# Gate projections one channel chunk later, and score merging ahead of the last step's normalisation, in a hybrid attention and convolution block

## What was changed

In `conv_order` the B groups of a channel chunk follow the C and H groups of the next chunk, and the last chunk's B groups stand alone at the end. The order in which the weights are placed in the ring is changed to match. In VectorE's program a slot begins with `merged` of step a, and `probabilities` of step a-1 come behind it. No instruction is added or removed.

```diff
--- before.py
+++ after.py
@@ -266,10 +266,12 @@
         def conv_order(u):
 
             groups = []
-            for cc in range(8):
-                for t in range(len(CT[u])):
-                    groups += [("C", cc, t), ("H", cc, t)]
-                groups += [("B", cc, t) for t in range(len(BT[u]))]
+            for cc in range(9):
+                if cc < 8:
+                    for t in range(len(CT[u])):
+                        groups += [("C", cc, t), ("H", cc, t)]
+                if cc:
+                    groups += [("B", cc - 1, t) for t in range(len(BT[u]))]
             nslots = len(STEPS[u]) + 3
             order, s = [], 0
             for g, item in enumerate(groups):
@@ -341,9 +343,12 @@
             place((u, "v"), win_d[1], [KC, 128], 1, (u, "v", len(VG[u]) - 1))
             for j in range(8):
                 place((u, "q", j), win_d[2 + j], [KC, 128], 1, (u, "q", j, len(QT[u]) - 1))
-            for cc in range(8):
-                for k, name in enumerate(("C", "H", "B")):
-                    place((u, name, cc), win_d[10 + 3 * cc + k], [KC, 128], 1, (u, name, cc, len(CT[u]) - 1))
+            for cc in range(9):
+                if cc < 8:
+                    for k, name in enumerate(("C", "H")):
+                        place((u, name, cc), win_d[10 + 3 * cc + k], [KC, 128], 1, (u, name, cc, len(CT[u]) - 1))
+                if cc:
+                    place((u, "B", cc - 1), win_d[9 + 3 * cc], [KC, 128], 1, (u, "B", cc - 1, len(BT[u]) - 1))
             for n in range(ND):
                 place((u, "wo", n), wout_d[n], [KC, NW], 2, (u, "wo", n, NB - 1))
             for q in range(FQ):
@@ -795,10 +800,10 @@
                 ns = len(STEPS[u])
                 for kind, a, t in conv_order(u):
                     if kind == "slot":
+                        if a < ns:
+                            merged(u, a)
                         if 0 <= a - 1 < ns:
                             probabilities(u, a - 1)
-                        if a < ns:
-                            merged(u, a)
                         if 0 <= a - 2 < ns:
                             split(u, a - 2)
                     elif kind == "H":
```

## The computation

```python
# reference, cut: one layer, p = x @ W_in split into [q | k | v | B | C | h]
proj = einsum("bsd,de->bse", x, w_in)
q, k, v, gate_b, gate_c, h = split(proj)
q, k = rope(q), rope(k)                       # 16 query heads, 2 KV heads of 64
attn = sliding_window_gqa(q, k, v, sinks)     # window 128, softmax with a sink per head
conv = gate_b * causal_depthwise_conv(gate_c * h, short_conv_w)   # 3 taps, 1024 channels
x = layer_norm(alpha * x + concat(attn, conv) @ w_out, ln1_g, ln1_b)
u = causal_depthwise_conv(x @ ffn_w_up, ffn_conv_w)
a, g = split(u)
x = layer_norm(alpha * x + (silu(a) * g) @ ffn_w_down, ln2_g, ln2_b)
```

## Baseline

| what | value |
|---|---|
| time, median of 3 runs | 2994.81 us (2994.32 to 3438.87) |
| profiled execution, its own time | 2998.12 us |
| profiled execution, span of the slowest core | 2996.6 us (cores 2978.6 to 2996.6) |
| TensorE matmul busy | 2713.3 us, 91% |
| VectorE busy | 1527.2 us, 51% |
| ScalarE busy | 730.5 us, 24% |
| GpSimd busy | 412.5 us, 14% |
| chain of waits that ended last | PE 79%, DVE 7%, issue 4%, DMA 4%, ACT 4%, POOL 1% |
| granted TensorE clock, mean of the slowest core | 0.963 of full speed |

### Its profile

How to read it: one execution, slowest core, us unless ns; L and a number is a source line. 1 busy time by engine, 2 the same in 40 slices (tenths; PEclk the granted TensorE clock), 3 DMA queues, 4 the chain that set the end, 5 groups by cost and what they waited for, 6 DMA issues and landing times.

```text
span 2996.6 us, 54792 instructions; the slowest of 8 cores (2978.6 to 2996.6 us)
## 1 busy us (share of the span) xinstructions
PE 2713.3 (91%) x20544; PEld 1922.8 (64%) x20544; DVE 1527.2 (51%) x2720; ACT 730.5 (24%) x1682; POOL 412.5 (14%) x427
## 2 busy tenths in 40 slices
PE   2978897699999999999869889969999999999994
PEld 2645576467866866866744334856687687687674
DVE  0466645265355355355654665444544544544566
ACT  1633303422022022022135332043202201201212
POOL 2300002310010010010153000041001001001005
PEclk9998999899999999999989999989999999999997
DMA  9522270443443543443766223616345344435332
GB/s 173 91 48 43 43 170 15 85 85 63 86 82 56 96 71 64 86 85 58 123 184 119 47 46 62 151 20 122 62 82 86 67 73 85 71 69 94 67 69 113
DMA packets 73235, 248.19 MB, mean 83 GB/s; under 512 B 7314, under 2 KB 23826, under 8 KB 67858
## 3 DMA queue, kind: packets, MB, share of 16 engines
q0 software_dynamic: 51728, 199.95, 39.3%
q1 hardware_dynamic: 21252, 44.74, 4.4%
HBM read 427.81 MB, written 16.78 MB: 148 GB/s over the span
## 4 chain that ended last, share of the span: by engine, by line
PE 79%; DVE 7%; issue 4%; DMA 4%; ACT 4%; POOL 1%; DVEq 0%; POOLq 0%; ACTq 0%
PE ps L384 52%; PE ps L530 16%; PE ps L498 6%; PE ps L520 2%; ACT arena L556 2%; DMA arena<-x 2%; POOL arena L939 1%; DVE arena L769 1%; DVE arena L719 1%; DVE arena L891 1%; DVE ps L717 1%; DVE arena L739 1%; DMA arena<-w_down 1%; DVE arena L817 1%; DMA arena<-w_out 1%
## 5 line engine op out<-in xcount | busy, mean ns | idle before, releaser
L384 PE MATMUL ps<-arena 128*128 128x342 bf16 (+3 forms) x11088 | 1734.4, 318 | 116.2 <-DMA arena<-x 55.3
L384 PEld LDWEIGHTS ps<-arena 128*128 128x128 bf16 x11088 | 1077.2, 98 | 753.9 <-issue 146.2
L530 PE MATMUL ps<-arena 128*128 128x256 bf16 x4928 | 547.2, 275 | 22.4 <-DMA arena<-w_down 14.9
L603 ACT ACTIVATE arena<-ps 128x342 f32<-128x342 f32 x528 | 238.8, 453 | 1248.2 <-PE ps L384 1248.1
L530 PEld LDWEIGHTS ps<-arena 128*128 128x128 bf16 x4928 | 483.3, 98 | 85.9 <-issue 26.1
L866 DVE TENSOR_SCALAR arena<-arena 128x1024 f32<-128x1024 f32 x176 | 132.0, 750 | 568.4 <-ACT arena L603 567.8
L891 DVE TENSOR_TENSOR arena<-arena,ps 128x256 f32<-128x256 f32 x384 | 157.4, 417 | 209.1 <-PE ps L530 194.5
L498 PE MATMUL ps<-arena 128*128 128x256 bf16 (+1 forms) x2176 | 251.6, 280 | 11.1 <-DMA arena<-w_out 9.0
L498 PEld LDWEIGHTS ps<-arena 128*128 128x128 bf16 (+1 forms) x2176 | 214.8, 99 | 45.9 <-issue 14.5
L919 POOL DMA_DIRECT2D arena<-w_up x176 | 116.3, 664 | 909.1 <-PE ps L384 701.2
L872 DVE SCALAR_TENSOR_TENSOR arena<-arena 128x1024 f32<-128x1024 f32 x176 | 226.0, 1284 | 19.2 <-DVE arena L869 0.9
(11 more groups left out here) (73 smaller groups left out, 1266.1 us busy)
## 6 DMA issues: line engine op xcount, KB each, us to landing
arena<-w_up POOLq DMA_DIRECT2D x176, 512.0 KB, 6.8
arena<-w_down POOLq DMA_DIRECT2D x64, 704.0 KB, 6.4
arena<-w_in POOLq DMA_DIRECT2D x68, 512.0 KB, 6.3
arena<-xtm SPq DMA_DIRECT2D x16, 1024.0 KB, 22.3
arena<-w_out POOLq DMA_DIRECT2D x16, 1024.0 KB, 9.7
out<-arena SPq DMA_DIRECT2D x16, 1024.0 KB, 4.0
arena<-ln SPq DMA_DIRECT2D x8, 1024.0 KB, 16.9
arena<-x POOLq DMA_DIRECT2D x8, 577.0 KB, 34.9
```

Source lines behind the costliest of these rows:

```text
L384: ins = pe.matmul(ps[:, b, 0:n], w[:, kc, :], src[:, kc, t0:t0 + n], start=(kc == 0), stop=(kc == KC - 1))
L530: ins = pe.matmul(ps[:, b, 0:NW], hT[cq][:, r * 128:(r + 1) * 128], w[:, cq, :], start=(cq == 0), stop=(cq == CQ - 1))
L603: act.activation(out=ubuf[:, 2 * (ch % 2) + h, t0:t0 + n], in_=ps[:, b, 0:n], func=AF.Copy).then_inc(free[b], 1)
```

## A guess before measuring

The prediction took TensorE to set the pace in the mixed stages, idling until ScalarE's exponentials free the banks. Gains of 28 - 3 + 1 + 5 = 31 us gave about 2964 us, range 2944 to 2984.

## Timing with the edit

Change in run time: -1.3%.

The changed kernel took 2956.36 us in the median (2953.84 to 2957.93) against 2994.57 us before. The ratio is 0.9867, with a 95% interval of 0.9848 to 0.9887, so about 38 us less.

What follows compares the result with a forecast made beforehand.

Steps and rivals of the forecast that it cites:

- The loop and its size: Mixed stages: normalisation, 1.19 us per slot, leaves the scores-merge-exponentials loop; 31 waits give back 0.9 us each, 28 us.
- Long gaps behind the convolution's taps: Mixed stages: TensorE's 4.24 us wait behind the two taps should become about 3 us, not vanish.
- The cost of the later normalisation: Mixed stages: normalised probabilities and masking end later, about when TensorE reaches transposes and weighted values; 3 us taken off.
- The clock term: Mixed stages: matmuls ran slowly after a long wait (306 against 151 ns); shorter waits give back 5 us.
- The later B groups: Convolution in the mixed stages: moving them changes little; the last chunk ends with its taps long done, perhaps 1 us.
- The forecast risk: Mixed stages: later masking holds TensorE in most of 68 steps, costing 34 us; 3000 us or slightly more, no separate chance.

## Afterwards

### Why the prediction was right

The main cause: in each attention step VectorE's normalisation of the last step's probabilities (`probabilities`) stood ahead of the merge of this step's scores (`merged`), inside a loop on which TensorE waited. The scores of a step could only be written when ScalarE's exponentials of the step before had freed their PSUM banks, and those exponentials waited for VectorE's merge. With VectorE's merge moved ahead of the normalisation and nothing else changed, the two mixed stages, in which convolution and attention run side by side, fell from 500.8 to 464.2 us on one core each (in the mean of eight cores from 500.5 to 464.1), and the time to 0.9883 of before (0.9828 to 0.9939). With the B groups alone moved behind the next chunk, the time was 1.001 (0.9968 to 1.0052) and the stages 497.3 us in the mean. The whole change gave 0.9867, that is 2994.57 to 2956.36 us, with the stages at 460.5 us.

- **The loop and its size held.** The forecast took 31 waits of TensorE, 2.0 us each (its reading began a little late in unit 0 and missed one of 3.94 us), and let every one give back 0.9 us of the 1.19 us that the normalisation occupies, 28 us in all. TensorE's wait for the exponentials fell from 66.2 to 37.3 us, by 29 us, and its idle time in the stages by 27.8. The run with the merge alone moved leaves every slot in its place, so single waits can be compared: the total fell by 26.4 us (66.2 to 39.8), 0.85 a wait. In unit 1 the long waits shrank by the normalisation's length (5.21 to 4.01, 5.27 to 4.07 us). In unit 0 six shrank by more, 1.4 to 1.8 us (6.94 to 5.20, 4.24 to 2.70), which the forecast had not allowed for; most short ones vanished, and two of 0.8 us stayed as they were. So the 0.9 us is right as a mean and not for every wait.
- **Length in the loop is what counts.** This was tested in both directions. Behind the second tap of a chunk of the convolution in unit 1, TensorE's gap was 4.0 to 4.1 us with nothing ahead of the merge and 5.2 to 5.3 with the normalisation. With VectorE's masking of the transposed probabilities (`split`) ahead of it instead, the gap was 4.74 us and the stages took 488.1 us; with both ahead, 5.88 us and 525.0 us, and the time was 1.0102 of before. In all of these VectorE executes the same instructions.
- **Long gaps behind the convolution's taps stay.** The forecast said that 4.24 us would become about 3 and not vanish, because VectorE works in order and the taps (its two products of 1.3 us over a whole chunk) are ahead of the merge either way. With the merge alone moved that gap was 2.70 us. With the whole change such gaps remain (five of 3.9 to 5.0 us on core 7, where there were ten of 3.2 to 6.9) and make up 21 of the 37 us still waited. The Trainium skill says the same of the engine's order: "Perfetto Trace Analysis", section "Tensor Engine Instruction (MATMUL, LD_WEIGHTS)", calls VectorE and ScalarE strict first in, first out. The trace of the kernel before agrees: in one slot the normalisation began at 1664.40 us, as the tap ended, and the merge at 1665.60, 1.20 us later, only when the normalisation was through.
- **The cost of the later normalisation was taken too high.** The forecast subtracted 3 us for transposes and weighted values that would wait for it. In one slot of the changed kernel, normalisation and masking ended at 1666.15 us, while the scores began at 1666.00 and the transposes at 1666.40. With the merge alone moved, TensorE's waits for the masking were 2.5 us in two times, as before (2.6 us): the later normalisation cost nothing that can be seen. With the whole change they are 3.5 us in two times, now ahead of the transposes. That one comes with the B groups: with these alone moved there was one such wait too, of 3.7 us.
- **The clock term was mis-sized.** The forecast counted 5 us for slow running behind long gaps. TensorE's busy time in the stages fell by 12.5 us for the same matmuls (429.9 to 417.4 us), with the granted clock up from 0.93 and 0.94 to 0.96 and 0.98 of full speed; with the merge ahead alone it fell by 10.6 us. This is the larger part of the miss of 8 us (2964 forecast, 2956 measured). No run varied the clock by itself, so that the shorter gaps raise it is read from rows and not shown. From the changed kernel to the kernel before, busy time rises with idle time over the orders tried (417.4 us at 43.1 idle, 425.5 at 62.6, 429.9 at 70.9). Beyond that it hardly does: with both normalisation and masking ahead of the merge, 23.7 us more idle time went with 0.5 us more busy time (94.6 and 430.4).
- **The later B groups: about 1 us was given, 3 to 4 us are seen.** In the mean of eight cores they took 3.8 us off the stages when added to the merge ahead (464.1 to 460.3), and 3.2 us when alone (500.5 to 497.3). In the ratios of the times this can't be told from zero.
- **The forecast risk did not come.** The forecast's way to the other side was that the masking, behind merge and normalisation, would hold TensorE in most of 68 steps; it holds it in two, as often as before.

The terms as measured on core 7: 29 us of loop waits, less 1 for the transposes' wait, and 12.5 of busy time, with the B groups' 3 to 4 us inside these, make the 40.3 us of stage time to within rounding; 38.2 us arrive in the median. The terms that were off all erred to one side (gains taken too low, the one cost too high), so the hit does not rest on terms that cancelled.

### What to carry to other kernels

- When two engines hand a small set of buffers back and forth, write down the loop that frees a buffer, and put whatever feeds it first in each engine's program. Work whose reader comes a stage later can fill the time while the other engine runs its part; here 1.19 us out of the loop was worth 36.6 us over 68 steps, without one instruction less.
- Count each wait by the smaller of its length and the time removed, not by the number of steps: over the 31 waits that gives 27.5 us, and 26.4 were measured with the merge alone moved, while 68 steps of 1.19 us would have promised 81 us.
- Busy time of TensorE is not fixed. If a change shortens long gaps (here ten of 3.2 to 6.9 us, of which five of 3.9 to 5.0 were left), look for a second gain in the granted clock: 12.5 us came with 27.8 us less idle time here. It is no fixed rate: 23.7 us more idle time, with both normalisation and masking ahead of the merge, cost 0.5 us of it.

### What the runs showed that was not expected

**A gap's length alone does not tell the pace after it.** Of the 31 waits for the exponentials before, 8 were followed by score matmuls at 0.27 to 0.30 us a pair instead of 0.22 to 0.24; of the 20 after, 2 were. In the run with the merge alone, core 1 had two gaps of 4.07 us; the scores after one took 0.24 us a pair, after the other 0.29. And on core 7 before, a gap of 3.94 us (first row) was followed by the quick pace and one of 3.22 us by the slow one:

```profile
159.80 0.24 PE L396 MATMUL ps<-arena 64*128 64x128 bf16 x2 [3.94 <-ACT arena L556]
...
361.52 0.29 PE L396 MATMUL ps<-arena 64*128 64x128 bf16 x2 [3.22 <-ACT arena L556]
```

And the quick pace behind a gap can be brief. In the changed kernel, ahead of the gap of 4.08 us and 1 us behind it:

```profile
1658.30 3.63 PE L389 MATMUL ps<-arena 128*128 128x512 bf16 x16
...
1667.06 2.54 PE L389 MATMUL ps<-arena 128*128 128x512 bf16 x6
```

That is 227 ns a matmul ahead of the gap and 423 ns behind it, though the scores in between had come back at 0.24 us. The granted clock was 1.00 of full speed over the first row and 0.55 over the second. These are the clock's two levels, 2.4 and 1.2 GHz. The Trainium skill gives 215.7 and 426.7 ns from start to start at 512 columns for them ("TensorE: Matmul & The Clock Gate", section "Wait — 56ns, not 53.3ns?"); the trace agrees within 6%, with rows that merge several matmuls and end with the last one's end.

**The loop had a second member.** VectorE's 17.2 us of waits for ScalarE's copy of C in the first unit went away too, and the merge ahead alone is enough for it: they were 0.9 us then. ScalarE's copy comes behind its exponentials, so these, when late, delay the copy: in the chain below the copy began at 213.85 us, right behind ScalarE's last work for the attention step (213.58). The copy delays VectorE's product of C and h (L812), and that product and the taps stand ahead of the next merge (L717). One such chain in the kernel before, core 7:

```profile
214.49 0.52 DVE L812 TENSOR_TENSOR arena<-ps,arena 128x342 f32<-128x342 f32 x1 [2.31 <-ACT arena L640]
...
217.86 1.29 DVE L821 SCALAR_TENSOR_TENSOR arena<-arena 128x1026 f32<-128x1026 f32 x1
...
220.27 0.69 DVE L717 COPY_PREDICATED ps<-arena,ps 128x512 f32<-128x512 uint16 x1
...
224.04 0.29 PE L396 MATMUL ps<-arena 64*128 64x128 bf16 x2 [6.94 <-ACT arena L556]
```

This fits the waits that shrank by more than the 1.19 us removed: all six lie in unit 0, this gap of 6.94 us became 5.20, and in unit 1, where no wait for the copy of C is listed before, none shrank by more than 1.21 us. No run took the copy out of the loop by itself, so its share is not measured.
